# Five runs of unread identity products left out of the second group of experts

## The edit

The list of places with unread products keeps only chunk 9 of the first group. The five places in the second group go. They were five of the uses of the two pairs of banks, so the number of times that each pair is emptied in this stage becomes 4 and 4, and from there on the second group takes the pairs in the other order.

```diff
-UNREAD_CHUNKS = [(0, 9)] + [(1, c) for c in range(2, HID_CHUNKS, 2)]
+UNREAD_CHUNKS = [(0, 9)]
...
-                  "pair0_emptied": 7, "pair1_emptied": 6, "bank0_emptied": 21, "bank1_emptied": 21,
+                  "pair0_emptied": 4, "pair1_emptied": 4, "bank0_emptied": 21, "bank1_emptied": 21,
```

## The computation

```python
def moe_swiglu(h, w_router, w_gu, w_down):
    t = h.reshape(b * s, d)
    logits = (t @ w_router).astype(jnp.float32)
    top_logit, top_idx = lax.top_k(logits, TOP_K)
    top_w = jax.nn.softmax(top_logit, axis=-1)
    gate = jnp.einsum('tk,tke->te', top_w, jax.nn.one_hot(top_idx, N_EXPERTS, dtype=jnp.float32)).astype(h.dtype)
    for e in range(N_EXPERTS):
        out = out + gate[:, e:e + 1] * swiglu(t, w_gu[e], w_down[e])
```

## Baseline

| | |
|---|---|
| median of 3 runs | 2002.56 us (2002.43 to 2003.55) |
| the profiled execution's own time | 2003.62 us |
| its span | 2001.8 us |
| TensorE products busy | 1962.6 us, 98% |
| VectorE busy | 1079.0 us, 54% |
| the chain that ended last | PE 92%, DMA 5%, issue 1%, DVE 1% |
| mean granted TensorE clock | 0.994 of 2.4 GHz |

### Its profile

The page is one execution under the profiler, slowest core; times in us unless marked ns, Lnnn a source line. Parts: engine busy times, 40 slices in busy tenths (PEclk is TensorE's granted clock), DMA queues, the critical chain, the costliest instruction groups (busy, mean ns, idle before and its releaser), DMA issues.

```text
span 2001.8 us, 31830 instructions
## 1 busy us (share of the span) xinstructions
PE 1962.6 (98%) x13514; PEld 1242.9 (62%) x13514; DVE 1079.0 (54%) x2589; ACT 333.1 (17%) x724; POOL 66.5 (3%) x76
## 2 busy tenths in 40 slices
PE   9999999999999999999999989999999999999998
PEld 4897695999448976955333332334333544855997
DVE  3554746456645546467666500656620499466546
ACT  2242111111102421112000000000000232430100
POOL 0000000000000000000000000000000035000000
PEclk9999999999999999998999999999999999999999
DMA  8533643543335235217999999999999923316240
GB/s 354 200 108 130 259 154 124 195 169 148 118 139 200 106 126 233 104 42 326 424 427 427 426 427 423 423 426 424 422 417 423 419 102 113 125 63 284 86 167 21
DMA packets 39472, 485.61 MB, mean 243 GB/s; under 512 B 4592, under 2 KB 4752, under 8 KB 7840
## 3 DMA queue, kind: packets, MB, share of 16 engines
q1 hardware_dynamic: 35856, 464.60, 57.2%
q0 software_dynamic: 3472, 18.95, 2.3%
HBM read 482.48 MB, written 1.05 MB: 242 GB/s over the span
## 4 chain that ended last, share of the span: by engine, by line
PE 92%; DMA 5%; issue 1%; DVE 1%; ACT 0%; SPq 0%; DVEq 0%
PE bank L427 50%; PE pair L427 43%; DMA weights<-in_moe_down 5%; DMA weights<-in_moe_up 1%; ACT hT L3227 0%; DMA const<-in_const 0%; SPq L3852 0%; DVE att L2019 0%; DVE att L2892 0%; DVE probT L1836 0%; DVE att L2020 0%; DVE big L2859 0%; DVE att L2891 0%; DVE big L2871 0%; ACT probT L3588 0%
## 5 line engine op out<-in xcount | busy, mean ns | idle before, releaser
L427 PE MATMUL bank<-weights,att 128*32 128x512 f32 (+2 forms) x2548 | 247.7, 522 | 4.5 <-issue 4.0
L2405 DVE STREAM_TRANSPOSE big<-big 32x64 f32<-32x64 f32 (+1 forms) x1056 | 237.4, 225 | 15.8
L427 PE MATMUL pair<-weights,big 128*32 128x512 f32 (+2 forms) x1606 | 228.3, 586 | 11.4 <-DMA weights<-in_moe_down 11.4
L427 PE MATMUL bank<-weights,big 128*32 128x512 f32 (+2 forms) x1994 | 208.3, 540 | 6.5 <-issue 6.5
L427 PEld LDWEIGHTS bank<-weights,att 128*32 128x32 f32 (+1 forms) x2548 | 88.7, 110 | 154.5 <-issue 138.9
L427 PEld LDWEIGHTS pair<-weights,big 128*32 128x32 f32 (+1 forms) x1606 | 87.1, 120 | 142.3 <-issue 139.9
L427 PE MATMUL bank<-hT,weights 128*128 128x128 f32 (+1 forms) x976 | 164.9, 325 | 0.0
L427 PEld LDWEIGHTS bank<-weights,big 128*32 128x32 f32 (+1 forms) x1994 | 76.1, 114 | 130.4 <-issue 119.4
L427 PEld LDWEIGHTS bank<-hT,weights 128*128 128x128 f32 x976 | 144.8, 191 | 17.3 <-issue 6.6
L427 PE MATMUL pair<-weights,hT 128*128 128x512 f32 (+2 forms) x352 | 145.4, 570 | 1.2 <-ACT hT L3227 1.2
L427 PEld LDWEIGHTS pair<-weights,hT 128*128 128x128 f32 x352 | 66.6, 191 | 75.0 <-issue 73.4
(11 more groups left out here) (541 smaller groups left out, 2534.3 us busy)
## 6 DMA issues: line engine op xcount, KB each, us to landing
weights<-in_moe_up SPq DMA_DIRECT2D x84, 2048.0 KB, 15.4
weights<-in_moe_down SPq DMA_DIRECT2D x38, 2048.0 KB, 16.2
weights<-in_w_in SPq DMA_DIRECT2D x17, 2048.0 KB, 7.5
weights<-in_ffn_up SPq DMA_DIRECT2D x11, 2048.0 KB, 7.3
weights<-in_even_in SPq DMA_DIRECT2D x10, 2048.0 KB, 20.0
weights<-in_mem_wkv SPq DMA_DIRECT2D x8, 2048.0 KB, 7.3
weights<-in_odd_in SPq DMA_DIRECT2D x8, 2048.0 KB, 7.9
weights<-in_moe_down SPq DMA_DIRECT2D x12, 1024.0 KB, 14.8
```

Source lines behind the costliest of these rows:

```text
L427: ins = pe.matmul(o, lhsT, rhs, **flags)
L2405: ins = ve.transpose(dst, src)
```

## A guess before measuring

The prediction took weight loads to bound the second expert group, 39.5 us per two chunks against TensorE's 39.85; 0.35 us in each of five pairs, at most 1.8, became about 1 us gain: 2001.6 us, range 1999.0 to 2005.5.

## Measured

New time over old: 1.0018, so close to no change.

| | before | after |
|---|---|---|
| median of 20 runs each | 2003.22 us | 2006.64 us |
| lowest and highest | 2001.88 to 2005.73 us | 2005.57 to 2008.40 us |
| span of the profiled execution | 2001.8 us | 2003.8 us |
| its own time | 2003.62 us | 2005.57 us |

The ratio of after to before is 1.0018, with a 95% interval of 1.0012 to 1.0024: the kernel became slower by 3.4 us. The profiled execution of after is the fastest of its twenty, so its trace shows 2.0 us of the difference.

A forecast was written before the change was run, and what follows sets the result against it.

The forecast's parts named there:

- the weight loads set the end of the expert stage: Second expert group: eight loads per two chunks take 39.5 us at 425 GB/s; TensorE's 39.85 us only follows them.
- TensorE's 12.5 us of identity products: Second expert group: five runs of 2.50 us taken out, moving no byte; two chunks of TensorE fall to about 37.3 us.
- The forecast gain of about 1 us: Second expert group: products hold slots 0.35 us in each of five pairs, at most 1.8 us; about 1 us expected back.
- TensorE would wait about 2.2 us in front of every second chunk: Second expert group: TensorE needs about 37.3 us per two chunks, loads stay at 39.5, so it waits for weights.
- slow clocks after these waits would be hidden by the loads: Second expert group: a 1.7 us clock loss in each pair makes 39.0 us, still under the loads' 39.5.
- the rest of the kernel is untouched: Outside the second expert group: the prediction claimed no effect of the change and gave no cost.
- The sum: Second expert group: 39.85 against 39.5 us, five pairs, at most 1.8 us back; about 1 us gain expected, 2001.6 us.
- The strongest way to the other side: Second expert group: gaps slow products, slots free late, five 1.7 us losses reach the end, 2011 us; slower by over 0.2%: 0.12.
- the time would most likely stay within 0.2%: Whole kernel: chance 0.76 of staying within 0.2%, with 0.12 for faster and 0.12 for slower.

## Review

### Why the prediction was wrong

The main cause of the loss is not in the second group of experts, where the change acts, but behind it. Leaving out 50 identity products takes 200 instructions from TensorE's program and so moves all later code. Behind the experts TensorE jumps over a branch that is taken only when an expert has too many tokens. The code that has come in for the place it jumps to now ends 46 records (products and weight loads, as the profile lists them) after the jump, and TensorE stands for 2.69 us until the next instruction packet, a transfer that brings in code, has run. Behind the stop the granted clock was 0.83 of 2.4 GHz in 10 us, where it was 1.00 before the change, and 64 products took 8.77 us and not 7.41. With 200 instructions put back into the branch that is never taken, the changed kernel took 2002.39 us in place of 2006.64; with 56 such instructions added to the old kernel, which puts the later code at the same place in a packet to within two records, that one went from 2003.23 to 2006.32 us.

Point by point:

- That the weight loads set the end of the expert stage, and that TensorE's 12.5 us of identity products there lie off the path: right. With the products left out and the 200 instructions put back the whole kernel is at 0.9996 of the old time (0.9987 to 1.0005), no difference that these runs can tell from none. The forecast gain of about 1 us is of that size (2003.23 less 2002.39 is 0.84 us), but not shown.
- That TensorE would wait about 2.2 us in front of every second chunk: right in kind: 0.94 to 2.59 us, on average 1.7, in the four measured, each ending 0.09 us after a weight load had landed.
- That slow clocks after these waits would be hidden by the loads: right. One of the four gaps was followed by slow products (7.05 us for 48 and not 5.36), and a pair of chunks still took 39.8 us on average (40.13 us with the slow products).
- That the rest of the kernel is untouched: wrong, and this is the step that failed. No product, wait or load behind the experts is other than it was, but the place of their code is. The sum had no term for it. In the traces it is a stop of 2.69 us and 1.36 us of slow products, 4.05 us in all; by the medians of the changed kernel with and without the 200 instructions put back it is 4.25 us. The kernel was 3.4 us slower. Whether the 0.8 us up to 4.25 are a gain in the experts or scatter, these runs do not show.
- The strongest way to the other side, slow products after each new gap for 2011 us: the direction came true, the mechanism did not. With the gaps left as they are and the code put back the loss is gone.
- That the time would most likely stay within 0.2%: the ratio, 1.0018, does, but by luck. It is the size of a cost that the sum did not have, and 2006.64 us lies above the range, which ended at 2005.5.

That TensorE lacks code, and not data or a bank, is shown by where the stop falls. It tears a run of like transposes; the profile names no wait at it; an instruction packet runs in the same 2.8 us; and with 32 more instructions in the untaken branch of the changed kernel the stop comes 32 records earlier (after 14 in place of 46), lasts 4.64 us, and costs another 2.1 us (2008.70 against 2006.64). In all three kernels that have the stop, TensorE starts again 1.28 to 1.30 us after the packet has ended, though the stop began at three different places. Those three have 109 packets on that instruction queue (q8) in the whole program, the two kernels without the stop 108. The Trainium skill, page Runtime: NRT & Kernel Launch, section Instruction fetch mechanics, says that code comes in blocks of 16 KiB, 256 instructions, and that a taken branch to a block that is not there makes the engine wait for its fetch. The traces agree as to the size: the old kernel's 108 instruction packets with 1.77 MB make 16.4 KB each, and 56 instructions more acted as 200 fewer. The same section holds that crossing a block's end costs little and is mostly hidden; at this place it was not, with 2.69 us.

What stays open is why that packet comes so late. After the change none of that queue (q8 of the profile) runs from 1574.1 to 1579.2 us, while weight loads fill the DMA engines (417 to 420 GB/s around the stop); in all five traces it starts 4.6 to 5.1 us after the packet ahead of it has ended, with a stop or without. Whether it waits in line behind those loads, or is asked for late, was not tried. That the old kernel has no stop there is a matter of luck: the same packet runs in it as well, from 1581.0 to 1582.1 us, while TensorE still has loaded code to run.

### What to carry to other kernels

A change of executed work in a long unrolled program also moves all the code behind it, and a jump over a branch can then end close to the end of a code packet; here that alone was worth 3 to 6 us of 2003 (3.1 us when the old kernel's code was moved, 4.25 and 6.3 us between the changed kernel with 200 instructions put back and with none or 32). Before a difference of a few tenths of a per cent is put down to the change, look in the trace behind it for a gap that tears a run of like instructions, has no releaser and has an instruction packet in it; instructions in a branch that is never taken move the code back without changing what runs, and so part the two effects. Filler on an engine that only follows the loads could go here without a loss in its own stage, but without a gain that shows either; read the next stage too.

### What was not expected of the hardware

- A stop for code of 2.54 to 4.64 us on TensorE, set by where the code stands behind a jump, and of 46 records of loaded code that TensorE used up in about 3 us.
- After such a stop the granted clock was 0.83 in the next 10 us, where it was 1.00 without, and 64 products took 8.77 us and not 7.41.
- Gaps of 0.94, 1.65 and 1.77 us in the second group were not followed by slow products; one of 2.59 us was. The length of the gap alone did not decide it: after a wait of 3.05 us at the down products 64 products took 7.07 us at a granted clock of 1.00 in the 10 us from 1539, and in the changed kernel with its code put back, after 2.95 us at the same place, 8.77 us at 0.83.
- TensorE started again 1.28 to 1.30 us after the end of the instruction packet that it lacked, in three traces.
